# A decoder layer on eight cores: four groups of work take another place in the orders written out for the attention stage

## The edit

No operation is added or removed; all are in other places of the orders of ACT, DVE and PE. The forget gate's first five small steps go ahead of the squares of the recurrence; the low part of the queries goes ahead of the sums over blocks; the suffix sums go from the middle of pair 1's keys into pair 2's, the turning of the sums into pair 3's, and the copies behind them likewise. The two scans go behind the mask of pair 0, one on each side of its scaling. The recurrence becomes the first of the norms instead of the fourth, and the last two `rms` before `VF` stand ahead of the exponentials of pair 4. Six key matmuls instead of nine stand ahead of the queries' transposes. The low parts of the units K4 and K5 and the high parts of `VF` come later in their orders.

```diff
--- before.py
+++ after.py
@@ -412,7 +412,7 @@
         return pts[:, p % 2 if p < MOBAP else p - 2, :, :]
 
 
-    NORMS = [(LT + p, 1) for p in range(MOBAP)] + [(0, LT)] + [(LT + p, 1) for p in range(MOBAP, PAIRS)]
+    NORMS = [(0, LT)] + [(LT + p, 1) for p in range(PAIRS)]
     norm_of = {i: k for k, (n, cnt) in enumerate(NORMS) for i in range(n, n + cnt)}
 
     block = ctx.enter_context(nc.Block())
@@ -628,41 +628,41 @@
         for h in range(2):
             nc.scalar.activation(q_hi[own_head(h), :, h * ROWS:(h + 1) * ROWS], own_cols(B_QT, PAIRS)[own_head(h)], ACT.Copy,
                                  scale=-SCALE).then_inc(q_hi_done, 1)
+        act.wait_ge(q_lo_done, 2)
+        nc.scalar.activation(gelu[:, :, :], own_cols(B_QT, DC)[:, PAIRS:, :], ACT.Gelu_apprx_tanh).then_inc(gelu_done, 1)
+        nc.scalar.preload_act_table_set("natural_log_exp_and_others")
+        exponentials(0)
+        k_high(1)
         act.wait_ge(sums_mm, 1)
         nc.scalar.activation(ff_sums.rearrange("p t h -> p (t h)"), psum[:, B_SUMS, 0:ST * NFOX], ACT.Copy)\
             .then_inc(sums_copied, 1)
-        act.wait_ge(q_lo_done, 2)
-        nc.scalar.activation(gelu[:, :, :], own_cols(B_QT, DC)[:, PAIRS:, :], ACT.Gelu_apprx_tanh).then_inc(gelu_done, 1)
-        nc.scalar.preload_act_table_set("natural_log_exp_and_others")
+        pt_copy(0)
+        high("K", 5)
+        square(0)
+        exponentials(1)
+        k_high(2)
         act.wait_ge(sums_turned, 1)
         nc.scalar.activation(decay[0:NFOX, :], psum[0:NFOX, B_DECAY, :], ACT.Copy).then_inc(decay_hi_done, 1)
-        exponentials(0)
-        k_high(1)
-        high("K", 5)
-        pt_copy(0)
         high("VF", 0)
-        exponentials(1)
-        k_high(2)
-        square(0)
         pt_copy(1)
+        square(1)
         rms(0)
-        high("VF", 1)
         exponentials(2)
         k_high(3)
-        square(1)
+        high("VF", 1)
         pt_copy(2)
+        square(2)
         rms(1)
-        high("VF", 2)
         exponentials(3)
         k_high(4)
-        square(2)
+        high("VF", 2)
+        square(3)
         pt_copy(3)
         rms(2)
-        square(3)
-        high("VF", 3)
+        rms(3)
         exponentials(4)
         k_high(5)
-        rms(3)
+        high("VF", 3)
         pt_copy(4)
         exponentials(5)
         pt_copy(5)
@@ -852,6 +852,10 @@
         step(nc.vector.tensor_tensor(xc[:, :, :], xc[:, :, :], valid[:, :].unsqueeze(1).to_broadcast([P, LT, S]),
                                      ALU.mult))
         low("K", 3)
+        dve.wait_ge(ff_exp, 1)
+        dve.wait_ge(ff_read, 1)
+        step(nc.vector.tensor_scalar(ffz[:, 2, :], ffz[:, 0, :], 0.0, None, ALU.min))
+        log_ratio(lambda k: ffz[:, k, :])
         dve.wait_ge(decay_done, 2 * LT)
         sq_a = xb[:, :, 0:S]
         step(nc.vector.tensor_tensor(sq_a, a_t[:, :, :], a_t[:, :, :], ALU.mult))
@@ -860,12 +864,14 @@
         settled()
         nc.vector.tensor_scalar(th[:, :, :], th[:, :, :], 1e-32, None, ALU.max).then_inc(root_arg, 1)
         k_low(0)
-        dve.wait_ge(ff_read, 1)
-        dve.wait_ge(ff_exp, 1)
-        step(nc.vector.tensor_scalar(ffz[:, 2, :], ffz[:, 0, :], 0.0, None, ALU.min))
-        log_ratio(lambda k: ffz[:, k, :])
         settled()
         minus_log_sigmoid(lambda k: ffz[:, k, :])
+
+        dve.wait_ge(q_hi_done, 2)
+        for h in range(2):
+            at = (own_head(h), slice(0, PAIRS), slice(h * ROWS, (h + 1) * ROWS))
+            nc.vector.scalar_tensor_tensor(q_lo[at], own_cols(B_QT, PAIRS)[own_head(h)], -SCALE, f32(q_hi[at]), ALU.mult,
+                                           ALU.subtract).then_inc(q_lo_done, 1)
         following = ffcols[1]
         step(nc.vector.tensor_scalar(following[:, ST - 1], ffcols[0][:, ST - 1], 0.0, None, ALU.mult))
         settled()
@@ -878,31 +884,25 @@
         dve.wait_ge(root_done, 1)
         step(nc.vector.tensor_tensor(th[:, :, :], th[:, :, :], xc[:, :, :], ALU.mult))
         settled()
+        dve.wait_ge(kmask_in, 16)
+        mask_scores(0)
         recur(0)
+        normalise(0)
+        k_low(1)
         recur(1)
-        low("K", 4)
-
-        dve.wait_ge(q_hi_done, 2)
-        for h in range(2):
-            at = (own_head(h), slice(0, PAIRS), slice(h * ROWS, (h + 1) * ROWS))
-            nc.vector.scalar_tensor_tensor(q_lo[at], own_cols(B_QT, PAIRS)[own_head(h)], -SCALE, f32(q_hi[at]), ALU.mult,
-                                           ALU.subtract).then_inc(q_lo_done, 1)
         settled()
         dve.wait_ge(gelu_done, 1)
         for t in range(LT):
             nc.vector.tensor_tensor(y[:, t, :], xb[:, t, S - ROWS:S], gelu[:, t, :], ALU.mult).then_inc(lru_done, 1)
-        dve.wait_ge(kmask_in, 16)
-        dve.wait_ge(decay_hi_done, 1)
-        nc.vector.tensor_tensor(decay[ROWS // 2:ROWS // 2 + NFOX, :], psum[0:NFOX, B_DECAY, :], f32(decay[0:NFOX, :]),
-                                ALU.subtract).then_inc(decay_lo_done, 1)
-        mask_scores(0)
-        normalise(0)
-        k_low(1)
-        low("K", 5)
+        low("K", 4)
         mask_scores(1)
         own_values(0)
         normalise(1)
         k_low(2)
+        dve.wait_ge(decay_hi_done, 1)
+        nc.vector.tensor_tensor(decay[ROWS // 2:ROWS // 2 + NFOX, :], psum[0:NFOX, B_DECAY, :], f32(decay[0:NFOX, :]),
+                                ALU.subtract).then_inc(decay_lo_done, 1)
+        low("K", 5)
         mask_scores(2)
         own_values(1)
         normalise(2)
@@ -1175,7 +1175,7 @@
         pe.wait_ge(own_done, ST)
         for c in range(DC):
             rows_times("QG", c, own[:, c, :], B_QG, c == 0, c == DC - 1)
-        keys(1, range(0, 3))
+        keys(1, range(0, 2))
 
         pe.wait_ge(qg_copied, 1)
         pe.wait_ge(v_act_done, ST // 2)
@@ -1183,17 +1183,18 @@
         for j in range(BN // P):
             last = nc.tensor.transpose(psum[:, B_QT, j * P:(j + 1) * P], qg[:, j * P:(j + 1) * P], ident[:, :])
         last.then_inc(q_turned, 1)
+        keys(1, range(2, DC))
+        score(0)
+        keys(2, range(0, 3))
         suffix_sums()
-        keys(1, range(3, 7))
-        turn_sums()
-        keys(1, range(7, DC))
-        score(0)
-        keys(2, range(0, 5))
+        keys(2, range(3, 5))
         transpose_p(0)
         keys(2, range(5, DC))
         score(1)
         probs_times_values(0)
-        keys(3, range(0, 5))
+        keys(3, range(0, 2))
+        turn_sums()
+        keys(3, range(2, 5))
         transpose_p(1)
         keys(3, range(5, DC))
         mean_square(0)
@@ -1207,8 +1208,8 @@
         probs_times_values(2)
         keys(5, range(0, 5))
         transpose_p(3)
+        mean_square(2)
         keys(5, range(5, DC))
-        mean_square(2)
         mean_square(3)
         score(4)
         values("VF", 0, VCOLS)
```

## The computation

```python
proj = einsum('bsd,dn->bsn', x, w_in)                       # one input projection, S=512, D=1024
fq, fk, fv, ff, mq, mk, mv, lx, lg = split(proj)
log_f = log_sigmoid(ff + b_fgate)                           # 6 forget-gate columns
y_fox  = softmax(q k^T / 8 + F[t] - F[s], causal) v         # F = cumsum(log_f); 6 heads x 64
y_moba = softmax over own and past blocks (plain causal here) v   # 6 heads x 64, no forget gate
h_lru  = scan(a * h + u)                                    # recurrence, 256 channels, along S
y_lru  = gelu(lg) * h_lru
y = headwise_rmsnorm(concat(y_fox, y_moba, y_lru))          # mean of squares over each head of 64
x = layer_norm(alpha * x + y @ w_out)
x = layer_norm(alpha * x + (silu(x @ w_gate) * (x @ w_up)) @ w_down)
```

## Baseline

| | |
|---|---|
| median of three runs | 209.21 us (209.04 to 209.29) |
| the profiled execution, its own time | 209.88 us |
| its span, slowest core (core 1) | 208.2 us |
| spans of all cores | 205.0 to 208.2 us |
| TensorE busy | 192.0 us, 92% of the span |
| VectorE, ScalarE, GpSimd busy | 75.1, 61.2 and 14.1 us |
| DMA | 55.02 MB, 264 GB/s over the span |

### Its profile

One profiled execution on the slowest core, in us unless ns is written; L12 is line 12 of the kernel. 1 busy time (PEld: TensorE's weight loads), 2 busy tenths in 40 slices (PEclk: granted clock), 3 DMA queues, 4 the chain that ended last, 5 costly groups with the idle time before them and its releaser, 6 DMA issues.

```text
span 208.2 us, 2817 instructions; the slowest of 8 cores (205.0 to 208.2 us)
## 1 busy us (share of the span) xinstructions
PE 192.0 (92%) x1117; PEld 138.2 (66%) x1117; DVE 75.1 (36%) x167; ACT 61.2 (29%) x109; POOL 14.1 (7%) x25
## 2 busy tenths in 40 slices
PE   6899999999869899998599999999999999999960
PEld 6798888773457688786499976487754646464410
DVE  0468892257996542350402011380210100101135
ACT  2556432279734546144302110340000000000020
POOL 7500000000000032031200000000000000000000
PEclk9999999999979999999669999999999999999998
DMA  5999999999999993209306999999999999999301
GB/s 147 252 328 299 355 318 343 340 317 297 292 301 348 357 329 134 101 6 295 102 3 206 320 253 342 341 339 341 320 357 342 315 273 314 268 405 367 155 0 50
DMA packets 16349, 55.02 MB, mean 264 GB/s; under 512 B 2000, under 2 KB 2256, under 8 KB 16336
## 3 DMA queue, kind: packets, MB, share of 16 engines
q1 hardware_dynamic: 16336, 54.84, 80.7%
HBM read 54.57 MB, written 0.26 MB: 263 GB/s over the span
## 4 chain that ended last, share of the span: by engine, by line
PE 61%; DMA 15%; DVE 10%; ACT 6%; issue 3%; SPq 3%; DVEq 0%; ACTq 0%
PE psum L1258 19%; PE psum L1077 13%; DMA raw<-in_w_k 8%; DMA raw<-in_w_lx 6%; PE psum L1062 3%; PE psum L1063 3%; PE psum L1003 3%; PE psum L1001 3%; PE psum L1002 3%; PE psum L1064 3%; SPq L449 3%; PE psum L1133 3%; PE psum L1011 2%; PE psum L1267 2%; ACT w_hi L530 1%
## 5 line engine op out<-in xcount | busy, mean ns | idle before, releaser
L1001 PE MATMUL psum<-x_hi,w_hi 128*128 128x512 f32 x64 | 27.1, 423 | 0.0
L1002 PE MATMUL psum<-x_lo,w_hi 128*128 128x512 f32 x64 | 26.1, 408 | 0.0
L1003 PE MATMUL psum<-x_hi,w_lo 128*128 128x512 f32 x64 | 25.9, 404 | 0.0
L1062 PE MATMUL psum<-w_hi,x_hi 128*128 128x384 f32 (+1 forms) x48 | 18.0, 374 | 2.5 <-ACT norms L583 2.5
L1258 PE MATMUL psum<-raw,x_t 128*64 128x256 f32 x168 | 19.5, 381 | 0.0
L695 ACT ACTIVATE silu<-psum 128x256 f32<-128x256 f32 (+1 forms) x6 | 2.2, 366 | 56.0 <-PE psum L1267 56.0
L530 ACT ACTIVATE w_hi<-raw 128x1024 fp32r<-128x1024 f32 (+2 forms) x16 | 15.2, 951 | 9.9 <-DMA raw<-in_w_k 5.3
L390 DVE TENSOR_TENSOR w_lo<-raw,w_hi 128x1024 fp32r<-128x1024 f32 (+1 forms) x12 | 13.6, 1137 | 10.1 <-ACT w_hi L530 9.9
L1063 PE MATMUL psum<-w_lo,x_hi 128*128 128x384 f32 (+1 forms) x48 | 17.3, 360 | 0.0
L1064 PE MATMUL psum<-w_hi,x_lo 128*128 128x384 f32 (+1 forms) x48 | 17.2, 358 | 0.0
L1258 PEld LDWEIGHTS psum<-raw,x_t 128*64 128x64 f32 x168 | 12.3, 137 | 6.5 <-issue 1.6
(11 more groups left out here) (170 smaller groups left out, 270.1 us busy)
## 6 DMA issues: line engine op xcount, KB each, us to landing
raw<-in_w_gu SPq DMA_DIRECT2D x21, 512.0 KB, 17.7
raw<-in_w_qg SPq DMA_DIRECT2D x8, 512.0 KB, 17.2
raw<-in_w_o SPq DMA_DIRECT2D x8, 512.0 KB, 8.0
raw_late<-in_w_gu SPq DMA_DIRECT2D x7, 512.0 KB, 9.6
raw_more<-in_w_dn SPq DMA_DIRECT2D x7, 512.0 KB, 17.4
raw<-in_w_k SPq DMA_DIRECT2D x6, 512.0 KB, 17.4
raw_parts<-in_w_dn SPq DMA_DIRECT2D x6, 512.0 KB, 13.9
raw_last<-in_w_gu SPq DMA_DIRECT2D x6, 512.0 KB, 13.2
```

What stands on the lines that cost most here:

```text
L1001: nc.tensor.matmul(dst, part(w_hi, w)[:, at], x_hi[:, c, :], start=c == 0, stop=False)
L1002: nc.tensor.matmul(dst, part(w_hi, w)[:, at], x_lo[:, c, :], start=False, stop=False)
L1003: last = nc.tensor.matmul(dst, part(w_lo, w)[:, at], x_hi[:, c, :], start=False, stop=c == DC - 1)
L1062: nc.tensor.matmul(dst, x_hi[:, c, rows], part(w_hi, w)[:, at], start=c == 0, stop=False)
```

## Timing with the edit

New time over old: 0.951, so faster.

| | before | changed |
|---|---|---|
| forecast | | 200.0 us (198.4 to 203.6) |
| medians, first measurement | 209.25 us | 199.2 us |
| ratio, 95% interval | | 0.951 (0.9451 to 0.9568) |
| medians, chip C | 208.81 us | 199.13 us |
| ratio, 95% interval | | 0.9552 (0.9501 to 0.9602) |

The change makes the kernel 4.5 to 4.9% faster, and the time lies inside the range that was forecast. In some executions part of the cores ran for a stretch at a lower granted clock than the others; those executions are left out of the medians and ratios, and an experiment without a ratio is read by distances inside cores whose granted clock was 1.00 there.

The account below looks back on a forecast made before the run. TensorE's own timeline was taken as the bound. On core 1, waits 6.34 + 0.64 plus clock 4.09 less 0.70 gave 10.4, taken as 10.25; with core 6 slowest, 9.5 less. Forecast 200.0 us, range 198.4 to 203.6.

Parts of the forecast that it names:

- The four waits (6.34 + 0.64): TensorE, core 1: waits of 2.45, 0.53, 0.89 and 2.47 us go, each costing 0.16 more than printed.
- The clock (1.40 + 2.69): TensorE: two stretches partly at 1.2 GHz, behind the gate's wait and in VF, return 1.40 and 2.69 us.
- the rival that it falls once all the same: Clock still drops at the queries' turning, costing 1.40 to 2.69 us, giving 201.4 to 202.7; 7 in 100.
- The wait at L1184: Queries' transposes wait for `qg`; with three key matmuls moved behind, the wait grows 0.7 us to about 1.0.
- The margins: Spare before operands are needed: `q_lo` 1.8 us, first probabilities 1.3, fourth norm 0.6, five small gate steps 0.3.
- T to `score(5)`: From the queries' transposes (T) to `score(5)`, 43.1 us of TensorE work, taken for every core.
- Which core is last: Core 6, with the latest T before (56.65), becomes slowest at 198.7 us; core 1 reaches 197.95.
- The weights stay hidden: Last weight stream starts 9.6 us earlier against TensorE's 10.25, so 5.1 of 5.8 us spare are left.
- The sum: Core 1 gains 10.25 us up to `score(5)`; with core 6 slowest, the metric falls 9.5 from 208.2 to 198.7.

Follow-up runs that it names:

- each half: Kernel before with only the new order of the norms: 203.13 us, one execution; or changed kernel with the old order of the norms: 205.05 us, ratio 0.9826.
- the filled waits: Kernel before, its TensorE waits kept but filled with 18, 6 and 20 unit-matrix transposes: 207.97 us beside 211.21, 0.985 without interval.
- the copy made first: Changed kernel with ScalarE making the queries' copy `qg` ahead of the recurrence's root: 199.10 us beside 199.13, ratio 0.9539 to the kernel before.
- the late stream: Changed kernel with weight loads behind VF waiting for two further calls: stream starts 9.6 us later on core 0, last to end 104.8 there; no ratio.
- nine ahead: Changed kernel with nine key matmuls instead of six ahead of the queries' transposes: first key matmul of `keys(1)` to last scores 44.55 to 45.12 us; no ratio.
- gate-only: Changed kernel with the old order of the norms, keeping the gate, scan and query moves: 205.05 us, ratio 0.9826 to the kernel before.
- norms only: Kernel before with the new order of the norms alone; gate, scans and queries stay old: 203.13 us in one execution, 0.973 without interval.
- the scans first: Changed kernel with both recurrence scans ahead of the mask of pair 0: `score(0)` to `score(1)` 7.31 to 7.47 us, changed kernel 7.17 to 7.18; no ratio.

## Afterwards

### Why the prediction was right, and where it was off

- **The four waits (6.34 + 0.64) go.** Shown. All four are gone from all eight cores, and each half alone takes away its own two and leaves the others. But "exactly four" was read from core 1: six cores had a fifth, 1.00 ahead of `score(0)`, for the low part of the queries, and on them the gate's wait was 1.42 to 1.85. The change takes it away too, by the earlier `q_lo`, which the prediction counted only as a margin of 1.8.
- **The clock (1.40 + 2.69) comes back.** No core of the changed kernel has a dip, so the rival that it falls once all the same did not happen, though waits of up to 1.24 stood at L1184. That the 2.69 is a cost of its own is shown by the filled waits (1.5 to 2.8 by core). The 1.40 is right in the sum for core 1, but it is no cost of its own: without the dip the same time stands as waits for VectorE.
- **The wait at L1184 grows to 1.0 and costs 0.70.** Half wrong. It is 1.24, 0.69, 0.59 and 0.36 on four cores and absent on the other four. The step took core 1's times of `qg` and of the key matmuls for those of all cores. The cost is real on the cores that wait, core 4 with its 1.24 among them; taking it away by the copy made first did not shorten the whole by a measurable amount.
- **The margins.** `q_lo` 1.8 (forecast 1.8), first probabilities 1.2 (1.3), fourth norm 0.8 (0.6), the five small steps 0.55 (0.3). Counted forward from single rows of core 1, they held to a few tenths on core 4; the closest of them, 0.3, turned out 0.55 and was never used up.
- **T to `score(5)`, 43.1.** It was 42.68, 0.4 less. `score(1)` came at 67.73 (forecast 67.8) and `score(3)` at 84.33 (84.3); `mean_square(3)` came at 92.29 and not at 92.8. The excess is in the last round before VF: the term to mend is that round's work, not a wait.
- **Which core is last.** Wrong. Core 6 was to be last with 198.7; it had 196.4, and core 4 was, with 197.5. Taking each core's T from before was the step that failed: the latest T of the eight was 56.65 before and 55.87 after. Core 6 did not wait for `qg` before (its nine key matmuls from K1 to T took 2.20, where core 1 needed 2.51), so where a core does not wait, six of them bring T forward by 0.70. Chip C shows it cleanly: core 3 had K1 at 54.26 and T at 55.76, and was last with 197.4. Of the 1.2 us by which 197.5 undercuts 198.7, 0.8 is this arrival and 0.4 the work above. The time followed nearly as forecast, as every core has the same 43 us behind T and 99 behind `score(5)`; some of the nearness is luck, as the latest K1 of eight was 54.45 before, 53.64 here and 54.26 on chip C.
- **The weights stay hidden with 5.1 to spare.** Hidden in both profiled executions of the changed kernel; the 5.1 was mis-sized. I shifted the stream as a whole: 9.6 earlier at its start and at its end. By the share of its last five-microsecond window it took 85.6 us before (108.87 to 194.5 by the 0.90; the prediction has 194.7) and 87.5 after (99.22 to 186.7 by the 0.34 of the window 185 to 190). 5.1 - 1.9 is 3.2, and the late stream gave 3.7. That its later loads wait for places that the later tiles free would explain the 1.9; that was not tested. Nor is a spare worked out from the mean share of 16 DMA engines the whole story: on core 6 with the copy first, and on core 2 with nine ahead, the last pieces came after the share had fallen, and TensorE waited 0.9 and more for them. So the 3 to 4 us are no safe margin on every core.
- **The sum.** Forecast 9.5 for the profiled execution's span, measured 208.2 - 197.5 = 10.7 there. By the medians the gain was 10.0 in the first measurement (209.25 to 199.2) and 9.7 on chip C.

What stays open: why the cores reach K1 at different times, 52.4 to 54.3 in the two profiled executions of the changed kernel. No run here was about the stage ahead. Which core is last now hangs on that spread, on the wait at L1184 and, in a few places, on the last weights.

### What to carry to other kernels

Where one engine is dense up to the end, find its waits one by one and look for work of its own that is ready and can stand in front of each; the price of a reordering is then the sum of the waits, plus the clock they cost, less the new waits, each one checked by counting forward from single rows to the moment at which the operand is ready and the moment at which it is asked for. Read the waits of every core, not only of the slowest: a wait that one core lacks can be hidden there behind a slower stretch of its own. Test such a sum by halves: if they add up to the whole, as 5.7 and 3.8 did to 9.7, neither half hides the other. And when a stage gets faster, check the stream behind it by its length as well as its start, since an earlier start does not bring the end forward by as much.

### What the runs showed of the hardware

- Which waits cost clock. In the gate-only kernel 0.89 and 2.48 us of idle time with 1.8 us of work between them were followed by a stretch at 1.2 GHz (granted clock 0.71 over 5.87 us); the same two filled with transposes were followed by 1.00. A single wait at L1103 of 1.68 to 2.45 had a dip behind it on seven cores of the kernels before and norms only; waits of 0.72 to 1.85 had none on the other nine, so 1.8 us went either way. The 1.24 at L1184 of the changed kernel had none.
- Transposes of a unit matrix in fp32 hold the granted clock at 1.00, as the filled waits show: 1.00 in the window 100 to 105, where 20 of them stand ahead of VF.
- A weight load can wait where the matmul's row shows no bracket: the 0.34 us before L1121 with the scans first stood only in the row of the weight load.
- The mean share of the DMA engines can fall to a few hundredths while the last piece of a load is still on its way: TensorE waited 0.97 us for one at 189.75 on core 6 with the copy first, where half-microsecond windows from 187 to 189 show shares of 0.06 to 0.08.
